# Three stages of one encoder layer: the order of the beginning, products that start on half of k, and a finer tail

## The chip, the cores and the metric

The kernel runs on one core of a Trainium2 chip. The metric is device time in microseconds, the median of repeated runs. Beside the runs there is one execution recorded by the hardware profiler; the rows below are from that one.

## The reference

One layer of a streaming encoder on 4096 tokens of 1024 float32 features:

```python
u = rms_norm(h, norm1_g)
xr, yr, q, k, v = split(u @ w_in)              # 512 | 512 | 512 | 128 | 128 columns
rnn = rg_lru(causal_conv4(xr), ...) * gelu(yr)  # recurrent block, 512 wide
att = sliding_window_attention(q, k, v, sinks)  # window 128, 8 heads, ALiBi slopes
h = h + concat(rms_norm(rnn), rms_norm(att)) @ w_out
u2 = rms_norm(h, norm2_g)
h = h + moe(u2)       # 32 experts in 4 groups, the top 2 of one group, each 1024 -> 2 x 256 -> 1024
out = rms_norm(h, final_g)
```

Each expert takes the tokens routed to it in blocks of 128; each of its outputs is multiplied by the token's weight and added to the token's row of h.

## The kernel before

Three functions run one after the other, with a barrier between them. Matrix products keep float32's accuracy by splitting each operand into a high part (rounded to fp32r) and a low part (the rest): `product3` (line 108) makes three matmuls, low x high, high x low and high x high, into one PSUM bank. The high part is a copy by ScalarE, the low part a subtraction by VectorE, which reads the same source and the high part.

**project_and_mix** (to 915 us) takes 256 tokens at a time, 16 groups. `transpose_u` turns the scaled tokens into two PSUM banks (tp and sc), 8 transposes each; `take_hi` on ScalarE and `take_lo` on VectorE split each bank into u_hi and u_lo as a whole (128 x 1024). `project(g, m)` makes the 14 chunks of 128 columns of the projection, in the order v, k, four of q, four of x_rnn and four of y_gate; each has 8 steps of k with three matmuls, and goes to one of two banks in turn, so project(m) waits until ScalarE has copied project(m - 2) out (`take`). The order of each engine's work is written out by hand in its `group`; the transposes for the next group stand at the end of a group, ahead of the last product of the attention (`attend`, tile ot). In the last lines of a group ScalarE has the copies of yg, u_hi, gelu's square, gates and o, then the decays of the recurrence, and in the next group the copy of project(0), vT.

The beginning is special: the weights of the projection come in by 14 chunks of 512 KB through 6 staging buffers (`stage_w` on SP, waiting for the low part of the chunk five places earlier), and are split by `split_hi` and `split_lo`. Only when all are asked for does SP ask for the tokens of group 1 (`load_x`). VectorE first makes the slopes of the attention's bias (16 instructions and a fill, lines 562 to 565), then scales the first tokens; a chain of small instructions on lambda (lines 579 to 596) stands between the low parts of weights 6 and 7. ScalarE has in its first group, among copies of the projection, the high parts of weights 5 to 13 and the squares of the next tokens. The two PSUM banks are declared free (`a.sem_inc(proj_taken.sem, 2)`) behind the high part of weight 4. project(6) waits until all six copies before it are done.

**project_out** (915 to 1436 us) takes tiles of 128 tokens through w_out, adds x, stores h, makes the routing, and scatters token numbers and weights into lists in DRAM: one list for each expert, one for each bin, and one that holds nothing. A bin is the set of tokens whose later expert lies in a range; `BINS_END` gives the last expert of each. When that expert's blocks are added, the tokens of the bin are final, and their rows can be normalized and stored. At the end of the stage VectorE computes the plan: which block belongs to which step, and at which step of the expert loop which tile of 128 tokens of a bin is to be finished (lines 1253 to 1285, with tables of steps x bins). The lists are cleared at the start of the stage by POOL (`FILLS` pieces).

**run_experts** (1436 us to the end) makes 84 steps, six in each turn of a loop. A step gathers 128 rows of tokens, multiplies them with one expert's weights, and adds the result to the rows of h by an indirect DMA; beside that it may finish one tile of a bin (gather from h, square and sum, normalize, store). Two experts' weights are resident; SP's `load_weights` brings the next one when a buffer is free. Tiles that are not due before the last steps are left to the tail: turns of `TAIL_U` = 8 tiles, of which as many run as there are tiles left (`tail_turns`, a number read from the plan), in two halves. SP loads the indices of the tiles (`load_tile` into tidx) at the start of the turn, POOL gathers by them, ScalarE squares, POOL takes the root, VectorE normalizes, POOL stores. All engines walk through a loop of `NTI` turns, with a test in each turn.

Of the kernel before, what the change touches and what calls it, by code (L numbers as in the profile page):

```python
# [55 lines left out]
LIST = T + P  # L56
BINS_END = (7, 15, 23, 28, 29, 30, 31)
BINS = len(BINS_END)
# [56 lines left out]
def project_and_mix(nc, begun, x, norm1_g, w_in, conv_w, conv_b, w_rg, b_rg, w_ig, b_ig, lru_lambda, attn_sinks, mixT):  # L115


    with ExitStack() as ctx:  # L118
# [74 lines left out]


        consts_in = sig("consts_in", 0)
        const_ready = sig("const_ready", 0)
# [5 lines left out]
        x_squared, rms_done, x_scaled = sig("x_squared", TJ, TJ), sig("rms_done", 1, 1), sig("x_scaled", TJ, TJ)  # L202
        u_transposed = sig("u_transposed", TJ, TJ)
        u_hi_done, u_lo_done = sig("u_hi_done", TJ, TJ), sig("u_lo_done", TJ, TJ)
        v_transposed, v_taken = sig("v_transposed", 1), sig("v_taken", 1)
# [17 lines left out]
        @block.sync  # L223
        def _(sp):
            w_rows = w_in[0].rearrange("(k p) n -> p k n", p=P)

            def stage_w(m):
                for cut, c0 in pieces_of(m):
                    w_staged[m % NSTAGE].by(sp.dma_start(stage[m % NSTAGE][:, :, cut],
                                                         w_rows[:, :, c0:c0 + (cut.stop - cut.start)]))  # L230

            for j in range(TJ):
                x_in[j].by(sp.dma_start(xt[:, j], x_tiles[j]))
            sp.dma_start(g1[:], norm1_g[0].partition_broadcast(P)).then_inc(g1_in.sem, 16)
            for m in range(NCH):
                w_lo_done.wait(sp, 0, m - NSTAGE + 1)
                stage_w(m)
            sp.sem_inc(a_stored.sem, 16)
            sp.sem_inc(b_stored.sem, 16)

            def load_x(nxt, g):
                for j in range(TJ):
                    u_transposed.wait(sp, g, j + 1 - TJ)
                    x_in[j].by(sp.dma_start(xt[:, j], x_tiles[nxt * TJ + j]))

            def store_a(g):
                rnn_done.wait(sp, g, 1)
                sp.sem_inc(begun, 1)
                a_stored.by(sp.dma_start(mix_rows[:, 0:RC, bass.ds(g * TOK, TOK)], ao[:]))

            def store_b(g):
                ot_taken.wait(sp, g, TJ)
                sp.sem_inc(begun, 1)
                b_stored.by(sp.dma_start(mix_rows[:, RC:, bass.ds(g * TOK, TOK)], bT[:]))

            load_x(1, 0)
            store_b(0)
            with sp.Fori(1, NG) as g:
                load_x(sp.snap((g + 1) % NG), g)
                store_a(g - 1)  # L260
                store_b(g)
            store_a(NG - 1)
            for s in (x_in[0], x_in[1], a_stored, b_stored):
                sp.wait_ge(s.sem, 16 * (NG + 1))
# [30 lines left out]
        def _(pe):  # L295
            def transpose_u(g, j):
                x_scaled.wait(pe, g, j + 1)
                for k in range(KD):
                    ins = pe.transpose((tp, sc)[j][:, k], xt[:, j, k * P:(k + 1) * P], ident[:])
                u_transposed.by(ins)  # L300

            def project(g, m):
                if isinstance(g, int):
                    w_lo_done.wait(pe, 0, m + 1)
                proj_taken.wait(pe, g, m - 1)
                for k in range(KD):
                    ins = product3(pe, bank[m % 2][:, 0:TOK], w_cols(w_hi, k, m), w_cols(w_lo, k, m),
                                   u_hi[:, k], u_lo[:, k], k == 0, k == KD - 1)
                projected.by(ins)
# [45 lines left out]
            def group(g):  # L355
                u_lo_done.wait(pe, g, 0)
                for m in range(2 + G):
# [34 lines left out]
        def _(a):  # L392
# [9 lines left out]

            def take_hi(g, j):
                u_transposed.wait(a, g, j + 1)
                u_hi_done.by(a.activation(u_hi[:, :, j * P:(j + 1) * P], (tp, sc)[j][:], ACT.Copy))  # L405

# [7 lines left out]
            rms(-1)  # L414
            for j in range(TJ):
                take_hi(-1, j)
            for m in range(5):
                split_hi(m)
            a.sem_inc(proj_taken.sem, 2)
            a.sem_inc(gates_taken.sem, 1)  # L420
            a.sem_inc(ot_taken.sem, 1)
            def take(g, m, dst, scale=1.0):
                projected.wait(a, g, m + 1)
# [43 lines left out]
            def group(g):  # L467
                first = isinstance(g, int)
                take(g, 0, vT[:, CHUNK:])
                if first:  # L470
                    a.wait_ge(lambda_abs.sem, 1)
                    a.activation(lb[:], la[:], ACT.Exp, scale=-1.0).then_inc(lambda_exp.sem, 1)
                    split_hi(5)
                    split_hi(6)
# [8 lines left out]
                take(g, 2, qT[:, 0], scale=HD ** -0.5)  # L483
                for j in range(TJ):
                    if first:
                        split_hi(9 + 2 * j)
                        split_hi(10 + 2 * j)
                    square_x(g, j)
                    take(g, 3 + j, qT[:, 1 + j], scale=HD ** -0.5)
                rms(g)  # L490
                if first:
                    split_hi(13)
                take(g, 5, qT[:, 3], scale=HD ** -0.5)
# [25 lines left out]
                take(g, 13, yg[:, 3])  # L519
                for j in range(TJ):  # L520
                    take_hi(g, j)
                proj_taken.wait(a, g, NCH)
# [12 lines left out]
        def _(v):  # L535
# [11 lines left out]

            def take_lo(g, j):
                u_hi_done.wait(v, g, j + 1)
                u_lo_done.by(v.tensor_tensor(u_lo[:, :, j * P:(j + 1) * P], (tp, sc)[j][:],  # L550
                                             u_hi[:, :, j * P:(j + 1) * P].bitcast(F32), ALU.subtract))

# [8 lines left out]
            chained(v.tensor_tensor(pT[:, 3], pT[:, 1], pT[:, 2], ALU.min))  # L561
            for h in range(HEADS):
                for b in range(2):
                    chained(v.tensor_scalar(bias[:, b, h], pT[:, 3], 2.0 ** (-8.0 * (h + 1) / HEADS), None, ALU.mult))
            chained(v.memset(bias[0:CHUNK, 0, :, 0:CHUNK], NEG))
            v.wait_ge(g1_in.sem, 16)
            scale_x(-1)
            for j in range(TJ):
                take_lo(-1, j)
            split_lo(0)  # L570
# [3 lines left out]
            v.tensor_tensor(la[:], lam[:], lc[:], ALU.max).then_inc(lambda_abs.sem, 1)  # L574
            for m in range(2, 7):
                split_lo(m)

            v.wait_ge(lambda_exp.sem, 1)
# [17 lines left out]
            chained(v.tensor_scalar(neg_sink[:], sink[:], -1.0, None, ALU.mult))  # L596
            for m in range(7, NCH):
                split_lo(m)
            v.wait_ge(const_ready.sem, CONST_STEPS)
# [60 lines left out]
            def group(g):  # L660
# [11 lines left out]
                xr_free.by(v.tensor_copy(xr[:, :, 0:CONV - 1], xr[:, :, TOK:TOK + CONV - 1]))  # L672
                for j in range(TJ):
                    take_lo(g, j)
                gelu_sq.wait(v, g, 1)
# [15 lines left out]
SPLIT, ROW, RUN, LOAD, NTH, ITERS, COLS = 0, 1, 2, 3, 4, 5, 6  # L691
TAIL_SHIFT = 3
TAIL_U = 1 << TAIL_SHIFT
# [7 lines left out]
def project_out(nc, begun, x, mixT, rnn_out_g, attn_out_g, w_out, norm2_g, w_group_router, w_expert_router,  # L701
# [3 lines left out]
    with ExitStack() as ctx:  # L705
# [38 lines left out]
        tok0 = sb("tok0", [P, 2], I32)  # L744
        FILLS = 4
        FILL = NS * LIST // P // FILLS
# [541 lines left out]
def run_experts(nc, begun, plan, tiles, lists, h_rows, u_rows, w_gate, w_up, w_down, final_g, out):  # L1288
# [4 lines left out]
    with ExitStack() as ctx:  # L1293
# [93 lines left out]
        def _(sp):  # L1387
# [8 lines left out]
            def load_tile(at, dst, landed):  # L1396
                start = sp.value_load(tiles[0:1, bass.ds(at, 1)], min_val=0, max_val=NS * LIST - P)
                sp.dma_start(dst, lists[bass.ds(start, P), 0:1], allow_slow_non_contiguous=True).then_inc(landed.sem, 16)
# [14 lines left out]
            sp.dma_start(fg[:], final_g.partition_broadcast(P)).then_inc(fg_in.sem, 16)  # L1413
            load_weights(planned(sp, 1, NTH, E - 1), 1)
            n_iter = iterations(sp)
            with sp.Fori(0, NI) as g:
# [30 lines left out]
            with sp.Fori(0, NTI) as t:  # L1447
                with sp.If(t < n_tail):
                    t_stored.wait(sp, t, 0)
                    sp.sem_inc(begun, 1)  # L1450
                    for b in range(TAIL_U):
                        load_tile(t * TAIL_U + (NBLK + b), tidx[b][:], tidx_in)
                    sp.sem_inc(begun, 1)
# [3 lines left out]
            for b in range(RING):  # L1457
                sp.wait_ge(out_stored[b].sem, n_iter * 32)
                sp.sem_inc(begun, 1)
            sp.wait_ge(t_stored.sem, n_tail * (16 * TAIL_U) + 16)  # L1460
            sp.sem_inc(begun, 1)

        @block.gpsimd
        def _(pool):
# [80 lines left out]
            pool.wait_ge(y_added.sem, n_iter * (16 * U) + 32)  # L1545
            add_y(U - 1)
            pool.wait_ge(y_added.sem, n_iter * (16 * U) + 48)
            pool.sem_inc(begun, 1)
            n_tail = tail_turns(pool)
            with pool.Fori(0, NTI) as t:  # L1550
# [264 lines left out]
```

## Time and profile before

| | us |
|---|---|
| median of 3 runs | 2367.45 (2366.95 to 2370.2) |
| profiled execution | 2368.45 |
| its span | 2366.5 |
| TensorE matmuls busy | 2141.7 (91%) |
| VectorE busy | 1484.0 (63%) |
| ScalarE busy | 1293.1 (55%) |
| GpSimd busy | 760.6 (32%) |

A line of a timeline shows the start and the duration, the engine, the line of the kernel, the operation, out<-in, the number of instructions that follow one another, and in brackets how long the engine had been idle before and what released it. PE is TensorE, DVE VectorE, ACT ScalarE, POOL GpSimd, SP the engine that issues most of the DMAs; a q behind a name (SPq) means its instruction queue. Matmuls are pipelined and their ends are modelled.

### The profile page before, as it was taken

How to read it: one execution, taken by the hardware profiler on the slowest of the kernel's cores; microseconds unless marked ns; L12 is line 12 of the kernel's file. 1: busy time of each engine (PE TensorE's matmuls, PEld its weight loads, DVE VectorE, ACT ScalarE, POOL GpSimd, SP SyncE). 2: the span in 40 equal slices, each digit the busy share in tenths (PEclk: the TensorE clock that was granted, in tenths of full speed). 3: DMA queues.
4: the chain of work that ended last, by engine and by line, in shares of the span. 5: the costliest groups of instructions: out<-in, count | busy, mean ns of one | idle time of the engine just before them, and what ended most of it. 6: DMA issues, size and time to landing. Idle time of an engine off the chain costs nothing. (4 is left out here: it accounts for less than half of the span.)

```text
span 2366.5 us, 48476 instructions
## 1 busy us (share of the span) xinstructions
PE 2141.7 (91%) x13933; PEld 1869.7 (79%) x13934; DVE 1484.0 (63%) x2691; ACT 1293.1 (55%) x2476; POOL 760.6 (32%) x750
## 2 busy tenths in 40 slices
PE   5999999999999993999999983999998999999891
PEld 5999999999999992888888862878877777887781
DVE  6666556566566655677767765676657665766562
ACT  4656556665565654455555542565555655655552
POOL 2000000000000001244433332656655766665564
PEclk9999999999999996999999986999999999999995
DMA  7111111111111115433444436788898899989973
GB/s 174 37 36 35 35 35 39 58 35 40 40 35 35 35 35 165 163 143 142 142 145 148 144 114 196 183 233 204 211 295 260 231 271 253 239 225 283 253 175 111
DMA packets 265378, 333.41 MB, mean 141 GB/s; under 512 B 83761, under 2 KB 210737, under 8 KB 265330
## 3 DMA queue, kind: packets, MB, share of 16 engines
q1 hardware_dynamic: 209874, 219.84, 28.9%
q0 software_dynamic: 55472, 113.21, 19.8%
q8 instruction: 13, 0.21, 0.0%
q14 instruction: 19, 0.16, 0.0%
HBM read 262.76 MB, written 147.21 MB: 173 GB/s over the span
## 5 line engine op out<-in xcount | busy, mean ns | idle before, releaser
L110 PE MATMUL proj<-u_hi,w_lo 128*128 128x256 f32 x1792 | 524.1, 292 | 29.1 <-DVE u_lo L550 12.3
L111 PE MATMUL proj<-u_lo,w_hi 128*128 128x256 f32 x1792 | 508.2, 284 | 0.0
L112 PE MATMUL proj<-u_hi,w_hi 128*128 128x256 f32 x1792 | 508.0, 283 | 0.0
L110 PEld LDWEIGHTS proj<-u_hi,w_lo 128*128 128x128 f32 x1792 | 344.6, 192 | 46.8 <-issue 39.6
L111 PEld LDWEIGHTS proj<-u_lo,w_hi 128*128 128x128 f32 x1792 | 345.0, 193 | 1.2
L112 PEld LDWEIGHTS proj<-u_hi,w_hi 128*128 128x128 f32 x1792 | 344.8, 192 | 0.0
L879 POOL MEMSET unused<- 128x660 int32 x1 | 0.6, 648 | 901.5 <-POOLq L118 901.5
L110 PE MATMUL gu<-gu_hi,x_lo 128*128 (+1 forms) x680 | 275.5, 405 | 9.0 <-DVE gu_lo L1714 9.0
L112 PE MATMUL gu<-gu_hi,x_hi 128*128 (+1 forms) x680 | 268.0, 394 | 0.0
L111 PE MATMUL gu<-gu_lo,x_hi 128*128 (+1 forms) x680 | 266.2, 391 | 0.0
L1714 DVE TENSOR_TENSOR gu_lo<-gu_raw,gu_hi (+1 forms) x128 | 150.9, 1221 | 75.5 <-ACT gu_hi L1645 75.4
L1497 POOL DMA_INDIRECT h_rows<-ys,slot x87 | 165.6, 1903 | 65.8 <-DMA h_rows<-ys,slot 25.3
L1645 ACT ACTIVATE gu_hi<-gu_raw (+1 forms) x128 | 128.2, 1051 | 68.0 <-DMA dn_raw<-in_w_down 44.4
L110 PEld LDWEIGHTS gu<-gu_hi,x_lo 128*128 128x128 f32 x680 | 128.6, 189 | 33.9 <-DVE gu_lo L1714 9.0
L110 PE MATMUL yp<-dn_hi,h_lo 128*128 x336 | 135.3, 403 | 21.3 <-issue 21.3
L112 PEld LDWEIGHTS gu<-gu_hi,x_hi 128*128 128x128 f32 x680 | 128.2, 189 | 29.0
L111 PEld LDWEIGHTS gu<-gu_lo,x_hi 128*128 128x128 f32 x680 | 128.8, 189 | 25.8
L1709 DVE TENSOR_TENSOR x_lo<-tps_m,x_hi 128x1024 fp32r<-128x1024 f32 x86 | 105.1, 1223 | 69.3 <-ACT x_hi L1623 68.9
L1492 POOL DMA_INDIRECT out_dram<-hb,cidx x85 | 88.0, 1035 | 178.0 <-DVE hb L1733 154.9
L112 PE MATMUL yp<-dn_hi,h_hi 128*128 x336 | 134.6, 401 | 0.0
L111 PE MATMUL yp<-dn_lo,h_hi 128*128 x336 | 133.5, 397 | 0.0
L550 DVE TENSOR_TENSOR u_lo<-tp,u_hi 128x1024 fp32r<-128x1024 f32 x17 | 20.8, 1224 | 178.2 <-ACT u_hi L405 178.2
(334 smaller groups left out, 5037.9 us busy)
## 6 DMA issues: line engine op xcount, KB each, us to landing
gu_raw<-in_w_gate SPq DMA_DIRECT2D x32, 1024.0 KB
gu_raw<-in_w_up SPq DMA_DIRECT2D x32, 1024.0 KB
dn_raw<-in_w_down SPq DMA_DIRECT2D x32, 1024.0 KB
xt<-in_x SPq DMA_DIRECT2D x34, 512.0 KB, 4.7
mt<-mixT SPq DMA_DIRECT2D x34, 512.0 KB, 4.4
x_tile<-in_x SPq DMA_DIRECT2D x34, 512.0 KB, 5.1
h_rows<-h_tile SPq DMA_DIRECT2D x32, 512.0 KB, 4.4
u_rows<-u_tile SPq DMA_DIRECT2D x32, 512.0 KB, 2.7
```

The source lines that it names most:

```text
L110: pe.matmul(out, w_lo, x_hi, start=first, stop=False)
L111: pe.matmul(out, w_hi, x_lo, start=False, stop=False)
L112: return pe.matmul(out, w_hi, x_hi, start=False, stop=last)
L550: u_lo_done.by(v.tensor_tensor(u_lo[:, :, j * P:(j + 1) * P], (tp, sc)[j][:], u_hi[:, :, j * P:(j + 1) * P].bitcast(F32), ALU.subtract))
L879: then(pool.memset(unused[:], 0))
L1492: out_stored[q].by(pool.indirect_dma_start(out, rows_of(cidx[b]), hb[q][:], None, bounds_check=T - 1, oob_is_err=False))
L1497: y_added.by(pool.indirect_dma_start(h_rows, rows_of(slot[b]), ys[:, b % 2], None, compute_op=ALU.add))
L1645: a.activation(part(gu_hi, buf, n * KS, KS), part(gu_raw, buf, n * KS, KS), ACT.Copy).then_inc(gu_hi_done.sem, 1)
L1709: x_lo_done.by(v.tensor_tensor(x_lo[:, b % 2], tps[:], x_hi[:, b % 2].bitcast(F32), ALU.subtract))
L1714: v.tensor_tensor(part(gu_lo, buf, n * KS, KS), part(gu_raw, buf, n * KS, KS), part(gu_hi, buf, n * KS, KS).bitcast(F32), ALU.subtract).th ...
```

## The change

It has four parts.

- **Beginning.** VectorE makes the slopes of six heads first, and those of the last two heads and the fill behind the low parts of all weights; the chain on lambda stands behind them all. ScalarE declares the banks free right behind the first tokens' copies and then splits weights 0 to 5; the squares of the next tokens stand behind the split of weight 13. SP asks for the next tokens behind weight chunk 8.
- **Halves of k.** `take_hi`, `take_lo` and their semaphores work on four of the eight k at a time, in the order half 0 of both banks, half 1 of both; project(0) waits for half 0 before its first matmul and for half 1 before its 13th.
- **Bins.** The bin of experts 24 to 28 is cut at 27, so there are eight bins, and a list more; the lists are cleared in three pieces instead of four.
- **Tail.** Turns of four tiles (10 possible turns instead of 5). SP loads the indices of the first turn before the expert loop, and those of the next turn, whether there is one or not, when a turn's stores have landed. POOL reads the number of turns before it waits for the last sums.

```diff
-BINS_END = (7, 15, 23, 28, 29, 30, 31)
+BINS_END = (7, 15, 23, 27, 28, 29, 30, 31)
...
             for m in range(NCH):
                 w_lo_done.wait(sp, 0, m - NSTAGE + 1)
                 stage_w(m)
+                if m == NSTAGE + 2:
+                    load_x(1, 0)
...
                 for k in range(KD):
                     ins = pe.transpose((tp, sc)[j][:, k], xt[:, j, k * P:(k + 1) * P], ident[:])
-                u_transposed.by(ins)
+                    if k % KH == KH - 1:
+                        u_transposed.by(ins)
...
                 for k in range(KD):
+                    if m == 0 and k % KH == 0:
+                        u_lo_done.wait(pe, g, (k // KH + 1 - UH) * TJ)
                     ins = product3(pe, bank[m % 2][:, 0:TOK], w_cols(w_hi, k, m), w_cols(w_lo, k, m),
...
-            def take_hi(g, j):
-                u_transposed.wait(a, g, j + 1)
-                u_hi_done.by(a.activation(u_hi[:, :, j * P:(j + 1) * P], (tp, sc)[j][:], ACT.Copy))
+            def take_hi(g, j, half):
+                u_transposed.wait(a, g, UH * j + half + 1)
+                ks = slice(KH * half, KH * half + KH)
+                u_hi_done.by(a.activation(u_hi[:, ks, j * P:(j + 1) * P], (tp, sc)[j][:, ks], ACT.Copy))
...
-            for j in range(TJ):
-                take_hi(-1, j)
-            for m in range(5):
-                split_hi(m)
+            for half in range(UH):
+                for j in range(TJ):
+                    take_hi(-1, j, half)
             a.sem_inc(proj_taken.sem, 2)
             a.sem_inc(gates_taken.sem, 1)
             a.sem_inc(ot_taken.sem, 1)
+            for m in range(6):
+                split_hi(m)
...
-                for j in range(TJ):
-                    if first:
-                        split_hi(9 + 2 * j)
-                        split_hi(10 + 2 * j)
-                    square_x(g, j)
-                    take(g, 3 + j, qT[:, 1 + j], scale=HD ** -0.5)
+                if first:
+                    split_hi(9)
+                    split_hi(10)
+                    take(g, 3, qT[:, 1], scale=HD ** -0.5)
+                    split_hi(11)
+                    split_hi(12)
+                    take(g, 4, qT[:, 2], scale=HD ** -0.5)
+                    split_hi(13)
+                    for j in range(TJ):
+                        square_x(g, j)
+                else:
+                    for j in range(TJ):
+                        square_x(g, j)
+                        take(g, 3 + j, qT[:, 1 + j], scale=HD ** -0.5)
                 rms(g)
-                if first:
-                    split_hi(13)
...
+            slopes(range(HEADS - 2))
             v.wait_ge(g1_in.sem, 16)
             scale_x(-1)
...
-            for m in range(2, 7):
+            for m in range(2, NCH):
                 split_lo(m)
+            slopes(range(HEADS - 2, HEADS))
+            chained(v.memset(bias[0:CHUNK, 0, :, 0:CHUNK], NEG))
...
-TAIL_SHIFT = 3
+TAIL_SHIFT = 2
...
-        FILLS = 4
+        FILLS = 3
...
             load_weights(planned(sp, 1, NTH, E - 1), 1)
+            for b in range(TAIL_U):
+                load_tile(NBLK + b, tidx[b][:], tidx_in)
             n_iter = iterations(sp)
...
                 with sp.If(t < n_tail):
-                    t_stored.wait(sp, t, 0)
+                    t_stored.wait(sp, t, TAIL_U)
                     sp.sem_inc(begun, 1)
+                    nxt = sp.snap((t + 1) % NTI)
                     for b in range(TAIL_U):
-                        load_tile(t * TAIL_U + (NBLK + b), tidx[b][:], tidx_in)
+                        load_tile(nxt * TAIL_U + (NBLK + b), tidx[b][:], tidx_in)
...
+            n_tail = tail_turns(pool)
             pool.wait_ge(y_added.sem, n_iter * (16 * U) + 48)
             pool.sem_inc(begun, 1)
-            n_tail = tail_turns(pool)
```

`take_lo` changes as `take_hi` does, and ScalarE's and VectorE's `group` call both in the same order of halves.

## Rows read from the trace of the kernel before

**Rows 1.** Costliest groups: busy, mean ns, idle before and what ended most of it.
```profile
L110 PE MATMUL proj<-u_hi,w_lo 128*128 128x256 f32 x1792 | 524.1, 292 | 29.1 <-DVE u_lo L550 12.3
```
**Rows 2.** Timeline of TensorE at the end of group 0, 83.5 to 96 us.
```profile
87.14 1.09 PE L338 MATMUL ot<-pT,vb 128*64 128x256 f32 x8
...
89.07 0.38 PE L110 MATMUL proj<-u_hi,w_lo 128*128 128x256 f32 x1 [0.83 <-DVE u_lo L550]
```
**Rows 3.** Timeline of ScalarE over the same stretch.
```profile
85.51 1.02 ACT L405 ACTIVATE u_hi<-tp 128x1024 fp32r<-128x1024 f32 x1 [0.49 <-PE tp L299]
...
89.00 0.62 ACT L441 ACTIVATE bT<-ot 128x512 f32<-128x512 f32 x1
89.47 2.09 ACT L457 ACTIVATE ao<-rr,spn 128x256 f32<-128x256 f32 x4
...
93.42 0.37 ACT L424 ACTIVATE vT<-proj 128x256 f32<-128x256 f32 x1
```
**Rows 4.** Groups by line and shape, VectorE: a 512-wide read of PSUM.
```profile
L1729 DVE TENSOR_SCALAR ys<-yp,slot 128x512 f32<-128x512 f32 x84 | 62.7, 747 | 71.7 <-PE yp L112 67.3 <-DMA h_rows<-ys,slot 4.3
```
**Rows 5.** Timeline of TensorE in the beginning: project(5) and project(8).
```profile
47.43 0.55 PE L110 MATMUL proj<-u_hi,w_lo 128*128 128x256 f32 x1 [7.54 <-ACT qT L424]
...
60.43 0.28 PE L110 MATMUL proj<-u_hi,w_lo 128*128 128x256 f32 x1
```
**Rows 6.** Timeline of ScalarE in the beginning: weight chunk 4, next tokens' square.
```profile
23.19 1.06 ACT L409 ACTIVATE w_hi<-yg 128x1024 fp32r<-128x1024 f32 x1 [1.34 <-DMA yg<-in_w_in]
...
45.87 1.06 ACT L396 ACTIVATE ss<-xt 128x1024 f32<-128x1024 f32 x1 [9.31 <-DMA xt<-in_x]
```
**Rows 7.** Timeline of VectorE in the beginning: slopes, chain on lambda, scaling.
```profile
4.03 6.40 DVE L564 TENSOR_SCALAR bias<-pT 128x128 f32<-128x128 f32 x16
...
33.59 0.16 DVE L579 TENSOR_SCALAR ld<-lb 128x4 f32<-128x4 f32 x1
...
39.03 1.23 DVE L555 TENSOR_TENSOR w_lo<-ig,w_hi 128x1024 fp32r<-128x1024 f32 x1
...
54.41 2.48 DVE L545 SCALAR_TENSOR_TENSOR xt<-xt,rstd,g 128x1024 f32<-128x1024 f32 x2
```
**Rows 8.** Stretches: us, busy PE PEld DVE ACT POOL, PEclk, DMA share, GB/s.
```profile
28.00:30.00 2.00, 2.00 (x19) 2.00 (x18) 0.00 (x0) 1.55 (x2) 0.00 (x0) 1.00 1.22 293
44.00:46.00 2.00, 0.00 (x0) 0.00 (x0) 0.00 (x0) 0.13 (x1) 0.00 (x0) 0.70 1.01 409
...
2230.00:2240.00 10.00, 10.00 (x50) 8.35 (x49) 5.07 (x8) 3.52 (x6) 7.30 (x8) 1.00 0.81 212
```
**Rows 9.** Waits, 1436 to 1560 us: total, times, longest.
```profile
ACT gu_hi L1645 <- DMA dn_raw<-in_w_down: 14.5, 2, 8.3
```
**Rows 10.** Plan's wide instructions alone: us, busy VectorE, PEclk, DMA share, GB/s.
```profile
1423.80:1436.20 12.40, 7.19 (x6) 0.50 0.01 0
```
**Rows 11.** Timeline of all engines in the tail.
```profile
2315.25 10.03 SPq L1398 DMA_DIRECT2D tidx<-lists  x8
...
2328.73 1.05 POOL L1556 DMA_INDIRECT gu_raw<-h_rows,tidx  x1 [10.18 <-issue]
...
2337.87 0.99 POOL L1556 DMA_INDIRECT gu_raw<-h_rows,tidx  x1 [0.30 <-issue]
...
2358.47 2.03 POOL L1563 DMA_INDIRECT out_dram<-gu_raw,tidx  x1 [0.30 <-DVE gu_raw L1733]
```
**Rows 12.** Stretches of the tail, columns as in rows 8.
```profile
2316.00:2323.60 7.60, 0.00 (x0) 0.00 (x0) 0.00 (x0) 1.28 (x1) 1.59 (x1) 0.64 0.50 93
2323.60:2326.00 2.40, 0.00 (x0) 0.00 (x0) 0.00 (x0) 0.00 (x0) 0.00 (x0) 0.50 0.06 1
```
**Rows 13.** DMA, 2324 to 2367 us: packets, MB, share; issues, median to landing.
```profile
q0 software_dynamic: 2304, 4.64, 31.5%
...
out_dram<-gu_raw,tidx POOLq DMA_INDIRECT x8, 3.6
```
**Rows 14.** SP's tests of the tail's loop: ns min/median/max, first and last start.
```profile
L1447 SPq COMPARE_BRANCH  x5: 40/45/50, 2325.5 to 2327.5; - x5
```

More of the change, by code:

```diff
@@ L192, in staged_by @@
             return sum(len(pieces_of(c)) for c in range(m % NSTAGE, m + 1, NSTAGE))
+        UH = 2
+        KH = KD // UH
         consts_in = sig("consts_in", 0)
@@ L202, in project_and_mix @@
         x_squared, rms_done, x_scaled = sig("x_squared", TJ, TJ), sig("rms_done", 1, 1), sig("x_scaled", TJ, TJ)
-        u_transposed = sig("u_transposed", TJ, TJ)
-        u_hi_done, u_lo_done = sig("u_hi_done", TJ, TJ), sig("u_lo_done", TJ, TJ)
+        u_transposed = sig("u_transposed", UH * TJ, UH * TJ)
+        u_hi_done, u_lo_done = sig("u_hi_done", UH * TJ, UH * TJ), sig("u_lo_done", UH * TJ, UH * TJ)
         v_transposed, v_taken = sig("v_transposed", 1), sig("v_taken", 1)
@@ L234, in _ @@
             sp.dma_start(g1[:], norm1_g[0].partition_broadcast(P)).then_inc(g1_in.sem, 16)
-            for m in range(NCH):
-                w_lo_done.wait(sp, 0, m - NSTAGE + 1)
-                stage_w(m)
             sp.sem_inc(a_stored.sem, 16)
@@ L242, in load_x @@
                 for j in range(TJ):
-                    u_transposed.wait(sp, g, j + 1 - TJ)
+                    u_transposed.wait(sp, g, UH * (j + 1 - TJ))
                     x_in[j].by(sp.dma_start(xt[:, j], x_tiles[nxt * TJ + j]))
@@ L254, in store_b @@
                 b_stored.by(sp.dma_start(mix_rows[:, RC:, bass.ds(g * TOK, TOK)], bT[:]))
-            load_x(1, 0)
+            for m in range(NCH):
+                w_lo_done.wait(sp, 0, m - NSTAGE + 1)
+                stage_w(m)
+                if m == NSTAGE + 2:
+                    load_x(1, 0)
             store_b(0)
@@ L355, in group @@
             def group(g):
-                u_lo_done.wait(pe, g, 0)
                 for m in range(2 + G):
@@ L472, in group @@
                     a.activation(lb[:], la[:], ACT.Exp, scale=-1.0).then_inc(lambda_exp.sem, 1)
-                    split_hi(5)
                     split_hi(6)
@@ L519, in group @@
                 take(g, 13, yg[:, 3])
-                for j in range(TJ):
-                    take_hi(g, j)
+                for half in range(UH):
+                    for j in range(TJ):
+                        take_hi(g, j, half)
                 proj_taken.wait(a, g, NCH)
@@ L546, in scale_x, with take_lo @@
                                                        op0=ALU.mult, op1=ALU.mult))
[L548 to L551, printed above, removed]
+            def take_lo(g, j, half):
+                u_hi_done.wait(v, g, TJ * half + j + 1)
+                ks = slice(KH * half, KH * half + KH)
+                u_lo_done.by(v.tensor_tensor(u_lo[:, ks, j * P:(j + 1) * P], (tp, sc)[j][:, ks],
+                                             u_hi[:, ks, j * P:(j + 1) * P].bitcast(F32), ALU.subtract))
             def split_lo(m):
@@ L561, in _, with slopes @@
             chained(v.tensor_tensor(pT[:, 3], pT[:, 1], pT[:, 2], ALU.min))
[L562 to L565, printed above, removed]
+            def slopes(heads):
+                for h in heads:
+                    for b in range(2):
+                        chained(v.tensor_scalar(bias[:, b, h], pT[:, 3], 2.0 ** (-8.0 * (h + 1) / HEADS), None,
+                                                ALU.mult))
+            slopes(range(HEADS - 2))
             v.wait_ge(g1_in.sem, 16)
             scale_x(-1)
-            for j in range(TJ):
-                take_lo(-1, j)
+            for half in range(UH):
+                for j in range(TJ):
+                    take_lo(-1, j, half)
             split_lo(0)
@@ L596, in _ @@
             chained(v.tensor_scalar(neg_sink[:], sink[:], -1.0, None, ALU.mult))
-            for m in range(7, NCH):
-                split_lo(m)
             v.wait_ge(const_ready.sem, CONST_STEPS)
@@ L672, in group @@
                 xr_free.by(v.tensor_copy(xr[:, :, 0:CONV - 1], xr[:, :, TOK:TOK + CONV - 1]))
-                for j in range(TJ):
-                    take_lo(g, j)
+                for half in range(UH):
+                    for j in range(TJ):
+                        take_lo(g, j, half)
                 gelu_sq.wait(v, g, 1)
@@ L1396, in load_tile @@
             def load_tile(at, dst, landed):
-                start = sp.value_load(tiles[0:1, bass.ds(at, 1)], min_val=0, max_val=NS * LIST - P)
+                at = slice(at, at + 1) if isinstance(at, int) else bass.ds(at, 1)
+                start = sp.value_load(tiles[0:1, at], min_val=0, max_val=NS * LIST - P)
                 sp.dma_start(dst, lists[bass.ds(start, P), 0:1], allow_slow_non_contiguous=True).then_inc(landed.sem, 16)
@@ L1459, in _ @@
                 sp.sem_inc(begun, 1)
+            sp.wait_ge(tidx_in.sem, n_tail * (16 * TAIL_U) + 16 * TAIL_U)
+            sp.sem_inc(begun, 1)
             sp.wait_ge(t_stored.sem, n_tail * (16 * TAIL_U) + 16)
```

## The prediction

> **What bounds the kernel now.** I read the page first: TensorE is busy for 91% of the span, so only the places where it stands idle can give much. Its row of the projection [rows 1] holds 29.1 us of idle time, of which 12.3 is put down to VectorE's u_lo: the boundary between one group of 256 tokens and the next. The rest of that row lies in the first 62 us and is read in the timelines of the beginning [rows 5 to 8]. The middle stage leaves TensorE no gap that the change touches, apart from VectorE's plan at its end [rows 10]. In the expert stage I read which loads are waited for [rows 9], and then the tail, where TensorE has finished and the span's end hangs on loads, gathers and stores in a row [rows 11 to 14].
>
> **The change part by part.**
>
> *Halves of k at each boundary.* The last product of a group, ot, ends at 87.14 + 1.09 = 88.23, and project(0) of the next group starts at 89.07 after 0.83 us of idle time, released by the second u_lo [rows 2]. ScalarE's copies start at 85.51, once a whole bank is transposed, and last 1.02 each [rows 3]. With halves the first copy can start some 0.4 earlier; four copies of half the width are done at about 87.4, as before. VectorE takes 0.75 for 512 elements from a bank [rows 4], so the two subtractions of the first half of k are done by about 87.3 and the last one by 88.4. TensorE needs the first half at 88.23, and the second after 12 of the 24 matmuls of project(0), some 1.4 us later. The wait goes: 0.83 x 15 = 12.4, and with the mean that the page gives (12.3 over 15 boundaries, 0.82) the same; beside this, work that waits for nothing starts about 0.06 ahead of the modelled end, so 0.85 x 15 = 12.8. I take 12.8, with 10 and 15 as ends.
>
> What is late next is ScalarE: project(2) needs project(0)'s bank, whose copy stands behind the decays and runs 93.42 to 93.79 [rows 3]. Moved up, project(2) wants it at 88.2 + 5.74 = 93.9, two projections of 24 matmuls at 0.12 each behind. The slack is 0.15. Two more copies cost ScalarE little or 0.44: the 512-wide copy bT started at 89.00 and the next instruction at 89.47, so 0.47 apart, 4 x 0.47 = 1.88 against 2 x 0.92 from start to start; by its full duration of 0.62 it would be 4 x 0.62 against 2 x 1.02, 0.44 more [rows 3]. I take the first, as the row shows the overlap; with the other each boundary gives back 0.44 - 0.15 = 0.29, 4.4 in all.
>
> A rule speaks against cutting such copies in two: the Trainium skill, "VectorE: DVE Perf Modes", in its section on the TRN2 errata, has every instruction pay a fixed latency, so that many small tiles pay it tile by tile; for ScalarE from PSUM it gives 172 cycles at 1.2 GHz. By that, as an estimate, two more copies would cost 0.29 us at each boundary, and 0.14 x 15 = 2.1 us of the gain would go. The start-to-start time of 0.47 in [rows 3] speaks for copies that overlap, so that most of this stays hidden.
>
> *The beginning.* Today project(0) to (4) run early, then TensorE stands still for 7.54 us until 47.43, because project(5) needs a copy of qT that ScalarE has queued behind a square of the next tokens, which waited 9.31 us for xt [rows 5, 6]; SP asks for those tokens only after all weights. The granted clock falls in that pause already (0.70 in 44 to 46 [rows 8]), and the matmul after it takes 0.55 where one at 60.43 takes 0.28 [rows 5], so half the clock, 1.2 GHz. That second row of [rows 5] is the start of project(8), from where all runs evenly.
>
> With the change the tokens come among the weights, behind chunk 8; SP's wait ahead of them, for the first transposes, is met long before, so that the chunks queued behind it aren't held. Chunk 4 landed at 23.2 [rows 6]; a chunk of 524 KB takes 1.79 us at 293 GB/s, the tokens (1.05 MB) 2.56 at 409 [rows 8]. Chunk 13 lands at 23.2 + 9 x 1.79 + 2.56 = 41.9; it is copied by ScalarE (1.06) by 43.0 and subtracted by VectorE (1.23) by 44.2. Now the cover that is gone: four slopes of 0.40 and the fill of 0.5, moved from the front, and the chain on lambda, which took 33.59 to 39.03 = 5.4 while VectorE waited for weights anyway, now stand behind the last chunk [rows 7]: 44.2 + 2.1 + 5.4 = 51.7. The scaling of the next tokens (2.48 and 0.2) follows, 54.4, and the softmax's first addition, of 1024 elements (1.23), 55.7, which project(8) needs. TensorE's own limb: ScalarE, from 43.0 on, does two squares, the root with its table load and qT's last copy, some 4.1, so project(6) starts near 47.2; it lasts 24 x 0.12 = 2.9 at full clock and up to twice that at half, then scores 1.1 and project(7) 2.9: 54.1 to 57.0. So project(8) starts at 55.7 to 57.0, and I take 56.2: 60.4 - 56.2 = 4.2 gained. Ends: 1.5 (tokens slow the weights by twice their own time) and 5.5 (full clock, no slack lost). What is saved ahead of that, the slopes that leave the front and the banks handed over before the weights are copied, ends in waits for chunks and gains nothing more by itself.
>
> *The plan, with one bin more.* After the last token tile VectorE alone works, 1423.8 to 1436.2, at the end of the middle stage. The instructions that cover (steps x bins) are busy 7.19 us [rows 10] and grow from 7 to 8 bins: 7.19/7 = 1.0 lost, as nothing hides it (0.9 to 1.2). The clearing of the lists in three larger pieces, one list more, and the wider sums lie beside a fully fed TensorE: 0 (0 to 0.5 at the stage's start; if the cover were missing, that).
>
> *The start of the experts.* Four loads of lists' indices on SP, with their reads of the plan some 1.25 each (10.03 for eight [rows 11]), stand ahead of SP's loop: 5 us on the queue, and the loads of the third expert's weights are behind them. Only two weight loads were waited for here, the first two experts' [rows 9], and both are asked for earlier. 0, to 5 if they came to be waited for.
>
> *The bins.* The reference's routing gives 248, 205, 184, 205 and 177 tokens to experts 27 to 31. Cutting the bin 24 to 28 at 27 makes 36 tiles as before, but two more of them are due before the loop ends, and the tail has four real ones (30 and 31) instead of six. The trace agrees on the six: its tail moved 4.64 MB by the software queue [rows 13], 2 x 4 KB for each of 566 = 184 + 205 + 177 rows. Two more real tiles in the loop fall where DMA is busy for 0.81 at 212 GB/s and TensorE has no gap [rows 8]: 0.5, from 0 to 3.
>
> *The tail.* Before, eight index loads (10.03 us from 2315.25) held back the first gather to 2328.73, and the last real store began at 2358.47 [rows 11], 29.7 later; the last sum's transfer was over by 2323.6, where the rate falls from 93 GB/s to 1 [rows 12]. Now the indices lie there and the number of turns is read ahead, so the first gather can go some 2.3 us behind the last sum: 2325.8. From there, turns of four save two gathers of 1.3 before the first half is there (the eight stand 9.14/7 apart), two squares of 1.2 (1.06 as the square in [rows 6], and the read of its sum), and ahead of the second half two stores, as long as a gather: 29.7 - 2.6 - 2.4 - 2.5 = 22.2, last store at 2348.0, landed 3.6 later [rows 13] at 2351.6. What is late next is SP: it waits for these stores, loads four indices for a turn that never comes (5.0), and walks through nine empty turns of 0.5 instead of four (five tests of the loop from 2325.5 to 2327.5 [rows 14]): 2351.6 + 5.0 + 4.6 + 0.8 for the last landing = 2362.0 against 2366.5. Gain 4.5; ends 1 (the gather no earlier) and 9 (the empty turns shorter).
>
> The sum: -12.8 - 4.2 + 1.0 + 0.5 - 4.5 = -20.0 on the profiled execution, 2368.45 - 20.0 = 2348.4. That execution was 1.0 above the median of the runs, so 2347.4. A change under 0.2%, 4.7 us, is about what a measurement of this kernel can't tell from none.
>
> **Rivals.** *ScalarE takes the place of u_lo.* The small slack speaks for it, the overlap of the copies against it. Price 4.4 at most: 2351.8. Its chance holds both prices. By the fixed latency that the Trainium skill states in the section named above the price would be 2.1, which gives 2349.5.
>
> *The beginning gives nothing*, because all that was moved behind the last chunk is now the chain: decides if chunk 13 lands after 46.1 instead of 41.9. For it: VectorE's 10 us behind the last chunk are all serial. Against it: the stream went at 293 GB/s while chunks were free to land. 2347.4 + 4.2 = 2351.6.
>
> *The wait at the boundary stays*, with the halves' semaphores coming as late as the whole did (the second half of k being late instead): 2347.4 + 12.8 = 2360.2. Against it: 12 matmuls lie between the halves.
>
> *Slower: the tail needs two turns of four.* Then the turns are in series: index loads 5.0, which start once the first turn's stores have landed, their landing 1.4, and another 24 from gather to landing, less one empty turn, 30 in all: 2377. It decides at a fifth tile, if expert 30 or 31 had over 256 tokens or one step fewer were left for the tiles of 27 to 29. The counts speak against it.
>
> **How the numbers follow.** Forecast 0.58, ScalarE's limit 0.16, beginning without gain 0.14, the wait stays 0.05, two turns 0.03, several of the first three at once or a cost I don't see 0.04. The range goes from 2337 (all terms at their good ends but the least likely: 15 + 5.5 + 9 less 1.0, some 2339, and a little) to 2356 (both middle rivals at once). Faster 0.93, within 0.2% 0.04, slower 0.03.
>
> **What would show it.** The projection's row should lose u_lo as releaser of 12.3 us; if it shows the copy vT instead, ScalarE took its place. project(8) should start near 56, with VectorE unbroken from the last subtraction to the scaling. The plan's wide instructions should sum to 8.2. The first gather should stand about 2.3 behind the last sum, one turn should run, and SP should end last. The forecast fails if a second turn runs, or if the weights' stream is slowed by the tokens by more than their bytes.

## The result

| | before | changed |
|---|---|---|
| median, us | 2367.45 | 2357.58 (2354.47 to 2358.82, 5 runs) |
| ratio to before | | 0.9953 (0.994 to 0.9966) |
| span of the profiled execution | 2366.5 | 2356.7 |

About 10 us less, where 20 were forecast, and 1.6 above the upper end of the range. Where the time went shows when the profiled executions are laid side by side at points that both have (us, changed minus before, added up from the start; the step's own share in the last column):

| point | before | changed | difference | share | forecast |
|---|---|---|---|---|---|
| project(0) of group 1 | 89.07 | 85.21 | -3.9 | -3.0 beginning, -0.9 first boundary | -4.2, -0.85 |
| last projection | 891.2 | 874.8 | -16.4 | -12.5 fourteen boundaries | -11.9 |
| end of the plan | 1436.1 | 1422.3 | -13.7 | +0.9 plan, +1.7 start of the stage | +1.0, 0 |
| first expert step | 1468.6 | 1455.1 | -13.6 | | 0 |
| last expert step | 2303.0 | 2300.9 | -2.1 | **+11.5 expert loop** | +0.5 |
| end | 2366.5 | 2356.7 | -9.7 | -7.7 tail | -4.5 |

The expert loop gives back most of what the first stage gained. The other rows keep to the forecast or beat it, but for the beginning, which is smaller, and the start of the middle stage, which the sum had at 0.

**The boundaries.** In the list of the costliest groups (busy, mean ns | idle before, what ended most of it) u_lo has gone as a releaser, and 29.1 us of idle time [rows 1] are 12.8, of which 11.1 lie in the first 62 us:

```profile
L110 PE MATMUL proj<-u_hi,w_lo 128*128 128x256 f32 x1792 | 524.9, 293 | 12.8 <-ACT qT L431 6.4
```

In TensorE's timeline at the end of group 0 project(0) now follows the last product without a pause, as against [rows 2]:

```profile
84.19 1.09 PE L344 MATMUL ot<-pT,vb 128*64 128x256 f32 x8
85.21 0.39 PE L110 MATMUL proj<-u_hi,w_lo 128*128 128x256 f32 x1
```

ScalarE's timeline of the same stretch answers the rival on its copies ([rows 3]): half copies follow at 0.48 from start to start, and the copy of project(0) is done at 90.90, before project(2) starts at 91.06, which is 5.85 behind project(0), as in the kernel before (5.84). The period of a group is 52.88 instead of 53.77.

```profile
83.49 0.59 ACT L411 ACTIVATE u_hi<-tp 128x512 fp32r<-128x512 f32 x1
83.97 0.61 ACT L411 ACTIVATE u_hi<-sc 128x512 fp32r<-128x512 f32 x1
...
90.52 0.38 ACT L431 ACTIVATE vT<-proj 128x256 f32<-128x256 f32 x1
```

**The beginning.** TensorE's timeline shows project(6) and project(8), VectorE's the chain on lambda, the scaling and the softmax's first addition, and the view of stretches (us, busy PE PEld DVE ACT POOL, PEclk, DMA share, GB/s) the clock in between:

```profile
48.09 0.39 PE L110 MATMUL proj<-u_hi,w_lo 128*128 128x256 f32 x1 [2.71 <-ACT qT L431]
...
56.70 0.39 PE L110 MATMUL proj<-u_hi,w_lo 128*128 128x256 f32 x1
```

```profile
46.95 0.17 DVE L599 TENSOR_SCALAR ld<-lb 128x4 f32<-128x4 f32 x1
...
53.03 2.48 DVE L558 SCALAR_TENSOR_TENSOR xt<-xt,rstd,g 128x1024 f32<-128x1024 f32 x2
55.43 1.22 DVE L627 TENSOR_TENSOR ss<-sc,bias 128x1024 f32<-128x1024 f32 x1
```

```profile
50.00:52.00 2.00, 2.00 (x12) 2.00 (x12) 1.66 (x11) 0.00 (x0) 0.00 (x0) 0.54 0.00 0
```

project(8) starts at 56.70 (forecast 56.2, before 60.43 [rows 5]); both limbs reach it together, the addition's end at 56.65 and TensorE, whose project(6) ran near half the clock after the pause of 2.71 and took 4.6 to the scores at 52.66. Another 0.7 goes later in the group, 0.6 of it a wait of ot for pT. Of the five kernels here with this beginning this trace has the earliest project(8). In the other four it starts at 57.20 to 58.32, TensorE runs from project(6) to there without a pause, and the addition is done 0.05 to 1.24 ahead of it; project(0) of group 1 starts at 85.2 to 86.1 in the five, and at 89.0 to 89.8 in the four with the old beginning and undivided copies.

**The plan.** The same instructions as in [rows 10] (us, busy VectorE, PEclk, DMA share, GB/s) take 8.12 instead of 7.19. The further 1.7 at the stage's start belong to no edit that the runs could name: the time from the stage's first load to the plan's first wide instruction came out between 508.8 and 511.0 in the twelve kernels profiled here, and times near both ends occur with the change's parts and without them.

```profile
1409.10:1422.50 13.40, 8.12 (x6) 0.50 0.01 0
```

**The tail.** The chain of work that ended last has the transfer of the last sum; the timeline has the first gather, the last store and the index loads for a turn that never comes, as against [rows 11]:

```profile
2314.86 5.81 DMA h_rows<-ys,slot
```

```profile
2323.05 1.05 POOL L1581 DMA_INDIRECT gu_raw<-h_rows,tidx  x1 [6.60 <-issue]
...
2342.45 0.97 POOL L1588 DMA_INDIRECT out_dram<-gu_raw,tidx  x1 [0.30 <-issue]
2346.87 3.85 SPq L1418 DMA_DIRECT2D tidx<-lists  x4
```

The first gather stands 2.4 behind the last sum (2320.67), as forecast; the last store starts 19.4 behind the first gather, not 22.2. SP's index loads and empty turns end the kernel.

**The expert loop.** Three views show what is new there. First the test of SP's loop and the first instruction of the next turn (ns min/median/max, first and last start), the changed kernel around 1695 us:

```profile
L1438 SPq COMPARE_BRANCH  x1: 53/53/53, 1694.4 to 1694.4; - x1
L1438 SPq MOVE  x1: 34/34/34, 1699.2 to 1699.2; - x1
```

and the kernel before around 1650:

```profile
L1416 SPq COMPARE_BRANCH  x1: 50/50/50, 1649.5 to 1649.5; - x1
L1416 SPq MOVE  x1: 34/34/34, 1649.8 to 1649.8; - x1
```

The branch back to the loop's first instruction takes 4.7 us instead of 0.2, though nothing there waits for a semaphore. These times, called stalls below, sum to 62 us over the 14 turns, against 3.4. Second, the DMA queues from 1800 to 2000 us (packets, MB, share), the changed kernel:

```profile
q14 instruction: 16, 0.13, 0.2%
```

The kernel before has no such row in that window; over the whole execution the page has 19 packets there and, changed, this:

```profile
q14 instruction: 86, 0.70, 0.1%
```

That is code, in packets of 0.70 MB / 86 = 8 KB. From 1425 to 2310 us the trace has 74 of them, some five in each turn and one of them at 1697.6, within the stall shown above; the kernel before has 9. SP's loop is fetched again in every turn. Third, the waits of the expert loop (us in total, times, longest), before and changed: ScalarE waits longer for the weights that SP asks for.

```profile
ACT gu_hi L1645 <- DMA dn_raw<-in_w_down: 44.4, 8, 11.3
```

```profile
ACT gu_hi L1670 <- DMA dn_raw<-in_w_down: 61.1, 11, 14.3
```

On TensorE the loss is spread over three waits of the expert stage: of tps_m for the gathered rows xg 37.2 instead of 33.2, of yp 25.0 instead of 21.3 (for what, the view doesn't say), and of hp for hid 22.7 instead of 17.4. From the first to the last act_g TensorE stands idle for 54.0 us, before for 42.4; the difference is the loop's 11.5, but for 0.1.

### The profile page after: what moved, and what is told of

Same layout as the page of the kernel before. It is cut to its first block and busy times, and to the rows that moved or that the text cites. A ratio compares the mean times of both kernels' runs of the same rounds, so it can differ in the third digit from the quotient of the medians.

```text
span 2356.7 us, 48672 instructions
## 1 busy us (share of the span) xinstructions
PE 2143.0 (91%) x13933; PEld 1870.9 (79%) x13934; DVE 1486.4 (63%) x2722; ACT 1291.0 (55%) x2502; POOL 748.4 (32%) x742
## 5 line engine op out<-in xcount | busy, mean ns | idle before, releaser
L110 PE MATMUL proj<-u_hi,w_lo 128*128 128x256 f32 x1792 | 524.9, 293 | 12.8 <-ACT qT L431 6.4
L112 PE MATMUL proj<-u_hi,w_hi 128*128 128x256 f32 x1792 | 508.8, 284 | 0.0
L1522 POOL DMA_INDIRECT h_rows<-ys,slot x87 | 166.2, 1911 | 63.6 <-DMA h_rows<-ys,slot 21.8
L1670 ACT ACTIVATE gu_hi<-gu_raw (+1 forms) x128 | 128.2, 1051 | 77.9 <-DMA dn_raw<-in_w_down 61.1
L1648 ACT ACTIVATE x_hi<-tps_m 128x1024 fp32r<-128x1024 f32 x86 | 88.2, 1026 | 75.5 <-PE tps_m L1597 75.3
```

What stands on the lines that cost most here:

```text
L110: pe.matmul(out, w_lo, x_hi, start=first, stop=False)
L112: return pe.matmul(out, w_hi, x_hi, start=False, stop=last)
L1522: y_added.by(pool.indirect_dma_start(h_rows, rows_of(slot[b]), ys[:, b % 2], None, compute_op=ALU.add))
L1648: x_hi_done.by(a.activation(x_hi[:, b % 2], tps[:], ACT.Copy))
L1670: a.activation(part(gu_hi, buf, n * KS, KS), part(gu_raw, buf, n * KS, KS), ACT.Copy).then_inc(gu_hi_done.sem, 1)
```

## The experiments

**The theory**: the four index loads ahead of SP's loop, six instructions each, moved the loop's code to a place from which it no longer stays with the engine. **The rivals**: the two more tiles in the loop; the loads themselves, which hold back the third expert's weights.

**1. The loads behind the loop.**

```diff
             load_weights(planned(sp, 1, NTH, E - 1), 1)
-            for b in range(TAIL_U):
-                load_tile(NBLK + b, tidx[b][:], tidx_in)
             n_iter = iterations(sp)
...
+            for b in range(TAIL_U):
+                load_tile(NBLK + b, tidx[b][:], tidx_in)
             sp.wait_ge(raw_in[0].sem, 48)
```

> The changed kernel with its four first index loads of the tail moved from ahead of SP's expert loop to right behind it; all else as changed. Theory A (SP's loop code): the 24 instructions of these loads pushed the loop to a place from which it has to be fetched again in each turn (2.4 to 5.3 us of stall at the loop's first line, 14 times), so weights are asked for late; without them no stall at that line, no code fetches in the loop (73 packets of 8 KB between 1425 and 2300 us before), and 8 to 12 us less: 2346 to 2350. Theory B (two more tiles in the loop and their transfers): the stall at the loop's first line is covered by SP's slack, and the time stays within 3 us of 2357.6. The loads themselves end at about 2318, ahead of the last sum, so the tail should keep its length.

Measured: 2346.07 us, ratio 0.991 (0.9893 to 0.9927). The page has 19 packets of code on q14 again, the stalls sum to 3.5 us, the loop lasts 835.0 (ScalarE's first to last act_g; before 834.4, changed 845.9), and the wait for weights is back:

```profile
ACT gu_hi L1670 <- DMA dn_raw<-in_w_down: 46.0, 8, 11.3
```

The first gather comes at 2312.29, the end 33.5 later (changed: 33.7), so the loads cost the tail nothing. The new bin is still there, so the two more tiles are not the cause: they cost 0.6 here by the loop, and nothing that stands out of its spread: in the nine kernels here whose loop isn't fetched again it lasts 830.8 to 836.2. With this the kernel is where the forecast had put the change (2347.4).

**2. Room on SP, nothing moved.** The changed kernel, with its loads ahead of the loop:

```diff
+            for _ in range(100):
+                sp.sem_inc(begun, 1)
             store_b(0)
             with sp.Fori(1, NG) as g:
```

> The changed kernel with 100 semaphore increments that nobody waits for on SP in the first stage, where SP idles between the last request for tokens and the first store; the four index loads stay ahead of the expert loop. Theory A (place of the loop's code in blocks of 128 instructions of 64 bytes): 100 instructions move the loop from about 41 instructions into a block to about 13, from where it spans three blocks instead of four, so the code fetches in the loop and the stall at its first line go: 2346 to 2350. Theory C (the four loads themselves, and the third expert's weights asked for 5 us later, cost the time): no change, 2357.6.

Measured: 2347.2 us, ratio 0.991 (0.9894 to 0.9926), 20 packets, stalls 3.5, loop 831.2. A hundred more instructions make the kernel 10 us faster; the loads themselves are no cause.

**3. The same on the kernel before**, with 24, 64 and 128 increments at that place.

> The kernel before with 24 such increments on SP in the first stage and nothing else changed. Theory A: its expert loop moves from about 18 to about 42 instructions into a block and spans four blocks, so some five code fetches in each turn, a stall of 2 to 5 us at the loop's first line, and 8 to 12 us more: 2375 to 2380. Theories B and C: no change, 2367.5, as no tile, no load and no order is changed.

> The kernel before with 64 semaphore increments on SP in the first stage. If the place of the expert loop in blocks of 128 instructions decides, the loop (about 359 instructions, starting at about 18 in a block, now 82) spans four blocks, and its code is fetched again in each turn, as with 24: about 2380, and some 5 code packets in each turn. If the 24 instructions cost through their number or their time, 64 cost more than 24: over 2385.

> The kernel before with 128 such increments on SP in the first stage. If the place decides, a whole block of 128 instructions puts the loop where it was: no code fetches in the loop, no stall at its first line, and the time of the kernel before, 2368. If number or time of the instructions decides: over 2385. If blocks are of 256 instructions: about 2380.

| increments | median, us | ratio to before | packets on q14 | stalls, us | loop, us |
|---|---|---|---|---|---|
| 0 | | | 19 | 3.4 | 834.4 |
| 24 | 2380.15 | 1.0054 (1.0039 to 1.007) | 86 | 65.8 | 843.8 |
| 64 | 2379.38 | 1.0055 (1.0037 to 1.0073) | 87 | 63.6 | 838.8 |
| 128 | 2365.05 | 0.9994 (0.9978 to 1.0011) | 20 | 3.2 | 831.9 |

The page's row for 24 is the changed kernel's, the one for 128 nearly that of before. The loop of 838.8 is that of the fastest of the six runs with 64.

So it is neither the number nor the time of the instructions, but the place, and the place repeats within 128 instructions. If these are one packet of 8 KB, or block, an instruction has 64 bytes. Of the loop's length I have an estimate only, from the program's listing and the rows that one turn leaves: some 359 instructions, 2.8 blocks. By that it lies in three blocks from a start in the first 25 places of a block, and in four from any other. The five fetches in each turn would fit a store for four blocks in which the one ahead is fetched as well; that is an argument, and no run here measures the store's size.

**4. Halves alone.** The kernel before, with `take_hi`, `take_lo`, their semaphores and project(0)'s waits as in the change.

> The kernel before with the halves of k alone. Step of the prediction: 0.85 x 15 = 12.8 us less, 2354.6; the trace of the change has a period of 52.88 instead of 53.77 in the first stage, 0.89 x 15 = 13.4 less: 2354. If the expert stage gives part of an earlier start back whatever its code does (waits for transfers that don't start earlier), less of it arrives: 2356 to 2362.

Measured: 2353.62 us, ratio 0.9939 (0.9926 to 0.9953), 14.4 less by the ratio (11.1 to 17.5). The period is 52.88, the last projection ends at 878.1, 13.2 earlier, and the expert loop takes nothing of it (833.0). An earlier start does arrive at the end.

**5. The beginning alone**, the order of SP, ScalarE and VectorE as in the change, copies undivided.

> The kernel before with the new beginning alone (banks free at once, tokens asked for behind chunk 8, ScalarE's and VectorE's order), copies undivided, bins and tail as before. The prediction's step: project(8) starts 4.2 us earlier, 2368.4 - 4.2 = 2364. The trace of the change shows 3.0 at the end of the first group, 2365. Rival (nothing gained, because slopes and the chain on lambda are now the path): 2368. SP has as many instructions ahead of its expert loop as before, so no code fetches there.

Measured: 2364.86 us, ratio 0.9992 (0.9983 to 1.0001); the trace has 1.9 less at the last projection. That lies between the two theories, and the times don't part it from nothing. TensorE waits 4.52 ahead of project(6) here, and then runs at half the clock for longer than in the change:

```profile
52.00:54.00 2.00, 2.00 (x12) 2.00 (x11) 1.32 (x8) 0.00 (x0) 0.00 (x0) 0.50 0.00 0
```

**6. The old bins with turns of four**, on the version with the loads behind the loop.

```diff
-BINS_END = (7, 15, 23, 27, 28, 29, 30, 31)
+BINS_END = (7, 15, 23, 28, 29, 30, 31)
```

> The version with the four index loads behind the expert loop, with the seven bins of before; turns of four stay. Then six real tiles are left and two turns run in series. The prediction's rival for the slower side put a second turn at 30 us, less here the plan's 1.0 for a bin: 2346 + 29 = 2375. By the changed kernel's trace a turn takes 22.8 from the first gather to the last store's landing and 4.9 of index loads and 1.7 for their landing come ahead of the next gather, less one empty turn of 0.5: 2346 + 28 = 2374. If the two tiles that the new bin puts into the loop cost more than 0.5 there, the loop is shorter by that.

Measured: 2374.88 us, ratio 1.0032 (1.0019 to 1.0044), so 0.0122 or 29 us above the version with the new bin (its loop lasts 833.0): the forecast's rival for the slower side had its price right, and the new bin is what keeps the tail to one turn. In the timeline the second turn's first gather, at 2339.35, waits 9.65 for its indices.

**7. A shorter end.** On the version with the loads behind the loop:

```diff
-                with sp.If(t < n_tail):
+                nxt = sp.snap((t + 1) % NTI)
+                with sp.If(t + 1 < n_tail):
                     t_stored.wait(sp, t, TAIL_U)
                     sp.sem_inc(begun, 1)
-                    nxt = sp.snap((t + 1) % NTI)
...
-            sp.wait_ge(tidx_in.sem, n_tail * (16 * TAIL_U) + 16 * TAIL_U)
-            sp.sem_inc(begun, 1)
+            sp.wait_ge(tidx_in.sem, 16 * TAIL_U)
```

> The version with the four index loads behind the expert loop, in which SP waits for a turn's stores and loads indices only where a further turn follows. In the changed kernel SP ended last: 4.9 us of loads for a turn that never comes, then nine empty turns, 4.6. The step 'SP ends last' of the prediction says that both go: 9.5 less, 2346 - 9.5 = 2337. Rival: POOL's own empty turns or the last store end last instead, so 4 to 8 less: 2338 to 2342.

Measured: 2340.39 us, ratio 0.9885 (0.9871 to 0.99). From the last act_g to the end it takes 48.7 instead of 55.6, 6.8 less. SP's last wait ends at 2337.4, but the rival holds: POOL walks through its empty turns and then drains for 2.5 us, to 2340.2.

**8. More of the beginning.** On short_end, the chain on lambda behind `split_lo(8)`, and in ScalarE's first group:

```diff
                     split_hi(13)
                     for j in range(TJ):
                         square_x(g, j)
+                    take(g, 5, qT[:, 3], scale=HD ** -0.5)
+                    rms(g)
                 else:
...
-                rms(g)
-                take(g, 5, qT[:, 3], scale=HD ** -0.5)
+                    rms(g)
+                    take(g, 5, qT[:, 3], scale=HD ** -0.5)
```

> short_end, and in the beginning the chain on lambda moved from behind all weights to behind the low part of weight 8, where VectorE stood idle for 4.2 us, and ScalarE's last copy of q ahead of the root. In the changed kernel the softmax's first addition (which needs the chain to be done, 52.4) and TensorE's limb (project(6) at 48.1 behind the root) reached project(8) at the same time, 56.7. If both are the limits, project(6) starts 1.6 earlier and project(8) with it: 1.5 to 2 less than short_end, 2335.5. If the chain alone is the limit, 0 to 0.5 less.

Measured: 2335.14 us, ratio 0.9867 (0.9853 to 0.9882), 5.3 less than short_end where 1.5 to 2 were expected. The pause ahead of project(6) shrinks to 0.92 (short_end 4.71), and the clock is full from 46 on, where the changed kernel fell to 0.61 and 0.54:

```profile
46.34 0.38 PE L110 MATMUL proj<-u_hi,w_lo 128*128 128x256 f32 x1 [0.92 <-ACT qT L431]
```

```profile
46.00:48.00 2.00, 1.66 (x14) 1.66 (x15) 0.67 (x3) 1.97 (x5) 0.00 (x0) 1.00 0.00 0
48.00:50.00 2.00, 2.00 (x33) 1.87 (x35) 1.97 (x3) 0.76 (x2) 0.00 (x0) 1.00 0.00 0
```

project(6) starts 2.4 earlier than in short_end, and takes 3.1 to the scores instead of 5.1, with no idle time in either: so 2.0 of the first group's 4.7 (81.14 against 85.80) is the clock. The expectation had left out what the prediction had priced, project(6) at up to twice its time at half the clock: a pause costs the stretch behind it as well. Which of the two moves brings how much isn't parted. This is the fastest version, 32 us below the kernel before.

## Why the prediction missed

**The step that failed** is "The start of the experts": four loads on SP, "5 us on the queue", costed at 0, with 5 as its end, because the weights that were waited for are asked for earlier. That held (the weights of experts 2 to 10 are split 12.8 to 14.2 us earlier than before), but the cost that decided was not on the queue. The loads' 24 instructions moved the loop behind them, and its code had to be fetched again in each of 14 turns. Of the 62 us of stalls some 11 reached the end, probably because SP mostly runs ahead; ScalarE's wait for weights grew from 44.4 to 61.1 with them. That wait isn't the whole way: with 24 increments it is 51.2 and the loop 9.4 longer, with 64 it is 45.7 and 4.4. At which requests the stalls got through stays open. Experiments 1 to 3 show this from both sides. No term and no rival of the sum had it, so that the range ended too low.

The rule that bears on it: the Trainium skill, "Runtime: NRT & Kernel Launch", Instruction fetch mechanics, says that a taken branch to code outside the two pages that an engine holds must wait for a fetch. The rows agree (4.7 us at the branch back, with fetches beside it). The same section of the Trainium skill has the code refilled in blocks of 16 KiB, or 256 instructions. On SP the runs show packets of 8 KB and a place that repeats within 128, and the measurement decides.

**The boundaries**: forecast 0.85 each, measured 0.89, 13.4 in all against 12.8. The mechanism was right, and ScalarE, named as the next limit, stays just clear of it: its copy ends 0.16 before project(2) starts. The fixed latency that the Trainium skill, "VectorE: DVE Perf Modes", in its section on the TRN2 errata, holds against many small tiles took nothing that shows here. The copies overlap: each lasts 0.59 to 0.61, and the next starts after 0.48.

**The beginning**: 3.0 against 4.2. In the changed kernel's trace project(8) came within 0.5 of its estimate, and the rest went to a wait later in the group, which the sum had not followed. That closeness is in part luck, as the four other traces with this beginning have project(8) 1.0 to 2.1 behind the estimate. TensorE's limb is the mis-sized term: project(6) started at 48.1 to 48.7 instead of 47.2, and behind pauses of 2.7 to 5.1 it took 4.6 to 5.4 to the scores, the upper part of the 2.9 to twice that which the sum had allowed for. The rival "nothing gained" fell, but the chain behind the last weights stood close behind TensorE; experiment 8 took it away together with the pause.

**The plan**: 0.9 against 1.0; the 1.7 at the start of its stage stand against a term of 0 to 0.5, and their cause stays open. **The bins**: the counts were right, four real tiles and one turn, and the two more tiles cost nothing that stands out of the loop's spread. **The tail**: the mechanism held, down to SP ending last with loads and empty turns that nobody needs; its size was low, 4.5 against 7.7. Most of that is one mis-sized term, the 22.2 from the first gather to the last store, which was 19.4.

With the loads behind the loop the kernel is at 2346.07, against the forecast's 2347.4. That it is so close is in part luck: in the changed kernel's trace the boundaries and the tail brought 3.8 more than forecast, the beginning and the middle stage's start 2.9 less.

## What to carry to other kernels

An instruction added ahead of a loop can cost far more than its own time if it moves the loop's code: look for packets of code in the steady turns of a loop, and for a branch back that takes microseconds without a semaphore, before looking for a data transfer. Loads that only the work after a loop needs can stand behind it, if the loop's last sums take longer to land than they do. And where TensorE pauses, price the stretch behind the pause at the clock that it falls to, not the pause alone.

## What was not expected of the hardware

The code of SP's loop stays with the engine or is fetched in each turn by place alone: 24 or 64 more instructions far ahead cost 12 to 13 us of this kernel, 128 cost nothing, and 100 won 10 from another start. One branch back to code that is fetched again holds the engine for 2.4 to 5.9 us in these kernels. And the granted clock's fall behind a pause of 4.7 us made one projection 2.0 us longer, nearly as much as was won by shortening the pause (2.4).
